# Writing each expert's rows back one step earlier in GpSimd's order

### Which function is being tuned?

```python
for g in range(N_GROUPS):
    a = jnp.einsum("bsd,edf->bsef", h, w_gate[g])
    up = jnp.einsum("bsd,edf->bsef", h, w_up[g])
    hid = jax.nn.silu(a) * up * comb[:, :, g, :, None]
    y = y + jnp.einsum("bsef,efd->bsd", hid, w_down[g])
```

### What does the change do?

In the loop over the experts the write of an expert's rows moves one step forward: behind `gather(E)` now comes `put(E - 2)` and not `put(E - 3)`. Behind the loop two writes are left instead of three.

```diff
                 if E % EG == 0:
                     pool.wait_ge(tab_ready, E // EG + 1)
                 gather(E)
-                if E >= 3:
-                    put(E - 3)
-            for E in range(NE - 3, NE):
+                if E >= 2:
+                    put(E - 2)
+            for E in range(NE - 2, NE):
                 put(E)
```

### Where does the old version spend its time?

One profiled execution on the slowest core, in us unless ns is written; L12 is line 12 of the kernel. 1 busy time (PEld: TensorE's weight loads), 2 busy tenths in 40 slices (PEclk: granted clock), 3 DMA queues, 4 the chain that ended last, 5 costly groups with the idle time before them and its releaser, 6 DMA issues.

```text
span 3094.0 us, 46845 instructions
## 1 busy us (share of the span) xinstructions
PE 2843.7 (92%) x16210; PEld 2425.5 (78%) x16210; DVE 1935.2 (63%) x2807; ACT 1461.2 (47%) x2192; POOL 233.2 (8%) x116
## 2 busy tenths in 40 slices
PE   5889869997799998988999999999989979999999
PEld 3765557886599886777889998899867767789987
DVE  7532168996799653443379975899553443479964
ACT  3251337885555334553355543655334543355532
POOL 2330201110000002210000000000002110000000
PEclk9998969998899999998999999999999989999999
DMA  7710239997123223111322323222231112323222
GB/s 288 277 41 1 95 121 360 400 399 279 68 100 106 88 89 116 48 34 55 108 91 100 108 96 111 76 99 95 95 131 60 43 32 75 102 95 109 101 84 102
DMA packets 95234, 377.43 MB, mean 122 GB/s; under 512 B 10832, under 2 KB 11104, under 8 KB 92896
## 3 DMA queue, kind: packets, MB, share of 16 engines
q1 hardware_dynamic: 89072, 348.69, 32.0%
q0 software_dynamic: 4608, 16.78, 1.4%
q10 hardware_dynamic: 1456, 10.66, 0.9%
HBM read 363.50 MB, written 16.78 MB: 123 GB/s over the span
## 4 chain that ended last, share of the span: by engine, by line
PE 72%; DVE 9%; issue 8%; ACT 5%; DMA 4%; POOL 1%; SPq 0%; ACTq 0%; DVEq 0%; POOLq 0%
PE pb L1288 11%; PE pb L1289 11%; PE pb L1290 11%; PE pb L1617 9%; PE pb L1619 9%; PE pb L1618 9%; DMA m_raw<-in_moe_stream 4%; PE pb L1813 2%; PE pb L1784 2%; DVE m_lo L2165 2%; PE pb L1361 1%; POOL w_lo L555 1%; PE pb L1797 1%; ACT m_hi L784 1%; DVE SP L2573 1%
## 5 line engine op out<-in xcount | busy, mean ns | idle before, releaser
L1617 PE MATMUL pb<-bl,g_wh 128*128 128x256 f32 x2464 | 702.8, 285 | 30.4 <-DVE bl L2351 14.4
L1618 PE MATMUL pb<-bh,g_wl 128*128 128x256 f32 x2464 | 698.6, 284 | 0.0
L1619 PE MATMUL pb<-bh,g_wh 128*128 128x256 f32 x2464 | 698.4, 283 | 0.0
L1617 PEld LDWEIGHTS pb<-bl,g_wh 128*128 128x128 f32 x2464 | 474.1, 192 | 35.4 <-issue 24.5
L1618 PEld LDWEIGHTS pb<-bh,g_wl 128*128 128x128 f32 x2464 | 474.4, 193 | 1.8 <-issue 1.7
L1619 PEld LDWEIGHTS pb<-bh,g_wh 128*128 128x128 f32 x2464 | 474.3, 192 | 0.0
L555 POOL TENSOR_TENSOR w_lo<-raw,w_hi 128x1024 fp32r<-128x1024 f32 x72 | 177.8, 2472 | 1946.9 <-ACT w_hi L622 1946.9
L1288 PE MATMUL pb<-hl,w_hi 128*128 128x512 f32 (+1 forms) x688 | 283.2, 412 | 43.3 <-DVE hl L1911 14.3
L622 ACT ACTIVATE w_hi<-raw 128x1024 fp32r<-128x1024 f32 x196 | 206.0, 1054 | 224.6 <-PE pb L1290 199.7
L1289 PE MATMUL pb<-hh,w_lo 128*128 128x512 f32 (+1 forms) x688 | 272.5, 396 | 0.0
L1290 PE MATMUL pb<-hh,w_hi 128*128 128x512 f32 (+1 forms) x688 | 272.4, 396 | 0.0
(11 more groups left out here) (418 smaller groups left out, 5442.1 us busy)
## 6 DMA issues: line engine op xcount, KB each, us to landing
raw<-in_wstream SPq DMA_DIRECT2D x220, 512.0 KB, 3.4
m_raw<-in_moe_stream SPq DMA_DIRECT2D x192, 512.0 KB, 6.3
g_own<-in_gu_stream SPq DMA_DIRECT2D x44, 768.0 KB, 4.3
raw<-in_gu_stream SPq DMA_DIRECT2D x44, 768.0 KB, 4.2
ada_ring<-in_ada SPq DMA_DIRECT2D x8, 2048.0 KB, 9.1
g_own<-in_gu_stream SPq DMA_DIRECT2D x44, 256.0 KB, 3.1
hidf<-in_gu_stream SPq DMA_DIRECT2D x44, 256.0 KB, 3.0
adaw<-in_ada SPq DMA_DIRECT2D x4, 2048.0 KB, 22.9
```

The lines of the kernel that those rows point to most:

```text
L1617: pe.matmul(o, lh, rl, start=first and k == 0, stop=False, skip_group_check=True)
L1618: pe.matmul(o, ll, rh, start=False, stop=False, skip_group_check=True)
L1619: m = pe.matmul(o, lh, rh, start=False, stop=k == 3, skip_group_check=True)
```

### What were the times without the change?

| | before |
|---|---|
| time, median of 3 runs | 3096.16 us (3094.8 to 3096.59) |
| time of the profiled execution | 3096.16 us |
| its span | 3094.0 us |
| PE busy | 2843.7 us (92%) |
| DVE busy | 1935.2 us (63%) |
| ACT busy | 1461.2 us (47%) |
| POOL busy | 233.2 us (8%) |

### What was predicted before the run?

The prediction took TensorE and the weight stream together to limit the expert stage. A net loss of about 1.1 us in each of 13 turns, 14 us, gave 3110 us, range 3095 to 3136 us.

### Faster or slower?

The edit cost 0.83% of the run time.

| | before | after |
|---|---|---|
| time, median of 4 runs | 3096.04 us (3094.8 to 3096.59) | 3121.29 us (3120.22 to 3123.13) |
| span of the profiled execution | 3094.0 us | 3125.3 us |
| granted TensorE clock, mean | 0.956 | 0.954 |
| first to last put | 487.26 to 752.70 us | 487.53 to 780.25 us |

The kernel is slower: ratio 1.0083, interval 1.0065 to 1.01, or 25 us. The expert stage, from the first put to the last, grew from 265.4 to 292.7 us, by 27.3 us. The spacing of the puts grew with it: 12 turns took 221.3 us before (505.37 to 726.67 us), 18.4 us each, and 248.6 us after (507.14 to 755.71 us), 20.7 us each. The profiled execution after took 3127.26 us, 6 us above the median of its kernel, so the stage's growth is set against the 25 us only roughly.

A forecast was written before the change was run, and what follows sets the result against it.

The forecast's parts named there:

- what is full: Expert stage, about 487 to 727 us: TensorE busy 237.88 of 239.40 us, DMA share 1.01 at 396 GB/s; neither has spare time.
- a wait of TensorE for the gathered rows: Expert stage: each later gather lands after the transposes need it, stalling in-order TensorE; 14 us over the stage.
- 13 predicted turns: Expert loop, E = 3 to 15: these gathers go behind a put and get a shorter allowance of 7.8 us.
- 1.1 us of net loss for a turn: Expert stage, each of 13 turns: estimated loss on the path after delays and earlier evictions; 13 x 1.1 = 14 us.
- 1.2 us late: Each turn: put holds GpSimd 1.2 us, gather lands in 7.8 us; 9.0 us against an allowance of 7.8 us.
- one to three microseconds for engines shared with the put: Gather's landing: sharing its queue and the full DMA engines with the put's transfer may add one to three microseconds.
- evictions that come earlier: Each turn: a delayed TensorE lets weights run ahead, so two evictions and the put come a little earlier; no separate size.
- the strongest way to no loss: Expert stage: weight stream at 396 GB/s alone sets the pace, TensorE catches up; 3096 us; chance within 0.2% was 0.32.

### Why the prediction had the direction right and the size short

**The main cause.** The change set each 512 KB gather 1.3 us behind a 512 KB put, on DMA engines that had no share left (1.01 over the expert stage). Side by side, the two cost throughput that the rest of the turn did not make up: the stage's average fell from 396 to 357 GB/s and a turn grew from 18.4 to 20.7 us. Four combinations show that it is their neighbourhood:

| | gather needed in the same turn | gather needed a turn later or issued in mid-expert |
|---|---|---|
| put and gather back to back | 3121.29 us (the change) | 3117.35 us (second rows tile) |
| put and gather apart | 3095.04 us (gather first, put waits for its landing) | 3097.1 us (second rows tile, gather in mid-expert) |

The rows of the table differ by 20 to 26 us, the columns by 4 us or less. The kernel before took 3096 us. With the gather ahead of the put, but without the wait for its landing, it was 3121.81 us.

Where the throughput goes is shown only in part. In one turn the share of the DMA engines was 0.74 and 0.87 in two stretches, against 1.01 and 0.98 in the same stretches before. But they also moved less while busy: with the second rows tile the share over the stage was 0.98, 3% under that before, and the 367 GB/s were 7% under it. Why, stays open. Both transfers go through one queue of GpSimd's (its 16.78 MB are the 32 transfers of 512 KB), and a put and a gather side by side on different queues were not tried.

**Right: what is full.** The prediction said that TensorE and the weight stream limit the stage together and that neither has time to give away. That fits: when a turn's transfers were bunched, 20 to 25 us were lost with none removed or added.

**Right, but not the whole: slower, through a wait of TensorE for the gathered rows.** The wait appeared in all 13 predicted turns, 24.1 us in all. The forecast was 3110 us, the result 3121.29 us. But with a second rows tile, which took this wait away, the kernel still took 3117.35 us: the predicted wait was there, but a kernel without it was slower as well.

**Mis-sized: 1.1 us of net loss for a turn.** Measured were 25 / 13 = 1.9 us on the median time, and 2.3 us by the spacing of the puts. The prediction had the rows 1.2 us late and let one to three microseconds for engines shared with the put be about offset by evictions that come earlier. In one turn, transposes started 11.0 us behind the put, where it was 7.8 us before: 3.2 us late, of which 2.0 us are beyond the 1.2 us. The evictions gave back 1.4 us (10.4 us from the transposes to the next put before, 9.0 us after), which leaves 1.8 us. The put beside the gather made the difference: the gather then landed in 9.4 us. Sent out behind the evictions too, but with the put held back until it had landed, it took 6.8 us, and the kernel 3095.04 us.

**Missed: the weights are crowded too.** The prediction let only the gather suffer. With a second rows tile, so that no rows could be late, a weight tile loaded behind the two transfers needed 8.95 us to land (median before 6.3 us). Its split on ScalarE and VectorE came late, and with it the hidden rows and the low part of the next expert's rows, which stand behind it in VectorE's order. TensorE waited 17.2 us for that low part.

**Did not come: the strongest way to no loss.** The prediction's rival was that the weight stream alone sets the pace, so that a stall only lets the six weight slots fill and TensorE catches up. The slots did fill: ScalarE waited 30.5 us for slots that TensorE had not freed, 5.2 us before. But the weights were not the only thing to set the pace, and six slots hold half an expert's 12 tiles; loads wait for a free slot, and the DMA engines fell under full share. Whether more slots would help was not tried.

The Trainium skill, in "DMA: Bandwidth & Descriptors", section "Rules for kernel authors", says that DMAs issued from different engines run on the same 16 DMA engines and interleave. The traces agree: with GpSimd's put and gather side by side, the longest landing of a weight tile issued by SyncE was 8.9 us (500 to 730 us of the changed kernel), against 7.4 us before (500 to 700 us).

The same page, in the section "Queues, rings and completion order", says that each DMA engine takes turns between its queues a packet at a time. No run here tells how the turns were shared out.

### What carries over to other kernels?

On DMA engines that are already full, the place of a transfer in time counts, even where nothing is added: with two side transfers half a turn apart the kernel took 3096 us, and with the same two back to back 0.8% more. Before moving one, look at what is under way at its new place, and do not price only the transfer that moves: the main stream beside it may pay too. If two transfers must be issued from the same point, letting the second wait for the landing of the first was free here (3095.04 us against 3096.33).

### What did the runs show of the hardware that I had not expected?

Changing the order of two transfers in GpSimd's queue did not change the landing of the gather (9.4 us behind the put, 9.5 us ahead of it); the put went from 8.1 to 9.7 us. What helped was to set them apart, by a wait for the landing (3095.04 us) or by sending the gather out in mid-expert (3097.1 us).

DMA engines with a full share did not always move the same: with a second rows tile, 1.03 went with 213 GB/s in the 2 us in which the gather went out behind the put, and in the changed kernel with 417 GB/s in the first of the two stretches below.

The granted clock of TensorE fell from 2.4 to 1.2 GHz for about 3 us in 4 of the 13 turns of the changed kernel. Around one of them (0.75 is the mean of both levels), and in a turn without a fall:

```profile
558.00:564.00 6.00, 4.04 (x17) 3.20 (x16) 4.32 (x5) 3.20 (x4) 0.00 (x0) 0.75 1.03 417
...
642.00:648.00 6.00, 3.77 (x21) 3.28 (x22) 3.85 (x5) 4.20 (x5) 0.00 (x0) 1.00 1.02 416
```

The transposes at 560.67 us had waited 1.96 us for the rows, those at 644.23 us 2.78 us, so the longer wait was not the one that was followed by the fall. The four turns with a fall took 21.9 to 22.3 us from put to put, the other nine 20.0 us in the mean. With the waits filled by transposes the clock stayed at 1.00, a turn took 20.2 us, and the kernel was no faster.
